# Top-k index selection: three of the seven tiles counted on ScalarE as sums of signs

### Which function is being tuned?

```python
def dsa_attend(q, q_idx, w_idx, q_pos, k, v, k_idx, k_pos, t5_d, n_sel):
    dots = jnp.einsum('bqhe,bke->bqhk', q_idx, k_idx, ...) * (D_IDX ** -0.5)
    score = jnp.einsum('bqh,bqhk->bqk', w_idx.astype(jnp.float32) * (H_IDX ** -0.5), jax.nn.relu(dots))
    score = jnp.where(chunk_visible(q_pos, k_pos), score, NEG)
    _, sel = lax.top_k(score, n_sel)
    k_sel, v_sel = take(k, sel), take(v, sel)
    ...
```

### What was edited?

ScalarE now counts the three last tiles (896, 1,024 and 544 columns) in every round: the sign function of trial minus score, summed over a row. VectorE keeps the four tiles of 384 to 768 columns and counts scores below the trial. VectorE's update of the threshold moves from a round's end to the head of the next round, where it first waits for the three sums of ScalarE. ScalarE takes a round at the end of the same step of a block; between blocks it takes its rounds after all its copies of projections and outputs. In the mask parts of the three tiles, extra operations of VectorE first repair the threshold exactly.

```diff
+ACT_TILES = [t for t in INDEX_TILES if t >= NT - 2]
+DVE_TILES = [t for t in INDEX_TILES if t not in ACT_TILES]
+def most_below(t):
+    nk = tile_spec("D", t)[3]
+    return float(nk - 2 * N_SEL[t] if t in ACT_TILES else nk - N_SEL[t])
...
@@ ScalarE, attend, at the end of a step
+                    if kind == "C":
+                        for part in select_parts(block, s):
+                            count_below(part)
...
+            def count_below(part):
+                if part >= BITS:
+                    return
+                act.wait_ge(S["trial"], part + 1)
+                for t in ACT_TILES:
+                    n = INDEX_TILES.index(t)
+                    nq, _, _, nk, _, _ = tile_spec("D", t)
+                    cols = slice(MASK_AT[t], MASK_AT[t] + nk)
+                    act.activation(sel_mask[0:nq, cols], acc_s[0:nq, cols], ACT.Sign, bias=trial[0:nq, n:n + 1].bitcast(F32), scale=-1.0,
+                                   accum_out=n_found[0:nq, n:n + 1]).then_inc(S["counted"], 1)
...
@@ ScalarE, stage_copies, after the copies of projections and outputs
+                if proj == "C":
+                    for s in ("outputs", None):
+                        for part in select_parts(nb, s):
+                            count_below(part)
...
@@ VectorE, select
-                elif part < BITS:
-                    step(dve.tensor_scalar(trial[:, :], threshold[:, :], 1 << (BITS - 1 - part), None, ALU.bitwise_xor))
+                    dve.memset(trial[:, :], 0).then_inc(S["trial"], 1)
+                elif part <= BITS:
+                    dve.wait_ge(S["counted"], len(ACT_TILES) * part)
+                    step(dve.tensor_tensor(enough[:, :], n_found[:, :], n_most[:, :], ALU.is_le))
                     settle()
+                    step(dve.copy_predicated(threshold[:, :], enough[:, :], trial[:, :]))
+                    settle()
+                    if part < BITS:
+                        dve.tensor_scalar(trial[:, :], threshold[:, :], 1 << (BITS - 1 - part), None, ALU.bitwise_xor).then_inc(S["trial"], 1)
                 if part < BITS:
-                    for n, t in enumerate(INDEX_TILES):
+                    dve.wait_ge(S["trial"], part + 1)
+                    for t in DVE_TILES:
+                        n = INDEX_TILES.index(t)
...
-                                               None, ALU.is_ge, ALU.add, accum_out=n_found[0:nq, n:n + 1]))
-                    settle()
-                    step(dve.tensor_tensor(enough[:, :], n_found[:, :], n_sel[:, :], ALU.is_ge))
-                    settle()
-                    step(dve.copy_predicated(threshold[:, :], enough[:, :], trial[:, :]))
+                                               None, ALU.is_lt, ALU.add, accum_out=n_found[0:nq, n:n + 1]))
                     settle()
                     return
...
+                if t in ACT_TILES:
+                    small = normal[0:nq, n:n + 1]
+                    step(dve.scalar_tensor_tensor(out=small, in0=th, scalar=-1.0, in1=th, op0=ALU.mult, op1=ALU.max))
+                    settle()
+                    step(dve.tensor_scalar(small, small, TINY, None, ALU.is_ge))
+                    settle()
+                    step(dve.tensor_tensor(th, th, small, ALU.mult))
+                    settle()
+                    step(dve.tensor_scalar(mask, acc, th, None, ALU.is_gt, ALU.add, accum_out=n_found[0:nq, n:n + 1]))
+                    step(dve.tensor_scalar(eq, acc, th, HUGE, ALU.is_le, ALU.mult))
+                    settle()
+                    step(dve.tensor_tensor(enough[0:nq, n:n + 1], n_found[0:nq, n:n + 1], n_sel[0:nq, n:n + 1], ALU.is_ge))
+                    step(dve.tensor_tensor_reduce(cs, eq, acc, 1.0, HUGE, ALU.add, ALU.min, above[0:nq, n:n + 1]))
+                    settle()
+                    step(dve.copy_predicated(threshold[0:nq, n:n + 1], enough[0:nq, n:n + 1], above[0:nq, n:n + 1].bitcast(I32)))
+                    settle()
```

### What did one profiled run look like?

The page is one execution under the profiler, slowest core; times in us unless marked ns, Lnnn a source line. Parts: engine busy times, 40 slices in busy tenths (PEclk is TensorE's granted clock), DMA queues, the critical chain, the costliest instruction groups (busy, mean ns, idle before and its releaser), DMA issues.

```text
span 3188.7 us, 47584 instructions
## 1 busy us (share of the span) xinstructions
PE 2968.2 (93%) x17994; PEld 2783.2 (87%) x18097; DVE 1422.7 (45%) x3335; ACT 931.5 (29%) x2279; POOL 772.9 (24%) x403
## 2 busy tenths in 40 slices
PE   7999999989999999999867787999989999999997
PEld 6999999979999999998646565788879999999995
DVE  3666544143222333224498987444562333222224
ACT  3777766131000000002522232444440000000014
POOL 2000002223333333432011111112023333433330
PEclk9999999999999999999876665999999999999998
DMA  5122122201111111110000010110011111111111
GB/s 145 49 80 62 55 59 87 74 28 47 47 46 42 44 46 39 48 51 17 12 19 17 18 31 1 28 29 28 7 32 44 44 46 39 48 51 43 42 33 55
DMA packets 209707, 138.13 MB, mean 43 GB/s; under 512 B 28082, under 2 KB 189554, under 8 KB 209586
## 3 DMA queue, kind: packets, MB, share of 16 engines
q1 hardware_dynamic: 208930, 136.27, 14.4%
q10 hardware_dynamic: 656, 0.26, 0.0%
HBM read 116.77 MB, written 19.71 MB: 43 GB/s over the span
## 4 chain that ended last, share of the span: by engine, by line
PE 79%; DVE 13%; ACT 4%; issue 2%; DMA 0%; POOL 0%; DVEq 0%; ACTq 0%; POOLq 0%
PE ps L1085 22%; PE ps L1087 21%; PE ps L1086 21%; DVE sel_mask L2073 5%; PE ps L1376 3%; PE ps L1197 3%; PE ps L1474 2%; PE ps L1355 1%; DVE Y L2249 1%; PE ps L1109 1%; PE ps L1343 1%; PE ps L1344 1%; DVE yc L2441 1%; DVE Hl L2475 1%; DVE sd L2437 1%
## 5 line engine op out<-in xcount | busy, mean ns | idle before, releaser
L1085 PE MATMUL ps<-Xh,w_hi 128*128 128x352 f32 (+3 forms) x3216 | 1057.6, 329 | 41.7 <-DVE Xl L2446 24.9
L1087 PE MATMUL ps<-Xh,w_lo 128*128 128x352 f32 (+3 forms) x3216 | 1042.7, 324 | 0.0
L1086 PE MATMUL ps<-Xl,w_hi 128*128 128x352 f32 (+3 forms) x3216 | 1042.1, 324 | 0.0
L916 POOL TENSOR_TENSOR w_hi<-w_raw,zero 128x1024 fp32r<-128x1024 f32 x154 | 292.8, 1901 | 1744.8 <-PE ps L1087 1145.7
L1085 PEld LDWEIGHTS ps<-Xh,w_hi 128*128 128x128 f32 (+1 forms) x3216 | 609.8, 190 | 48.3 <-issue 32.1
L1086 PEld LDWEIGHTS ps<-Xl,w_hi 128*128 128x128 f32 (+1 forms) x3216 | 611.0, 190 | 1.0
L1087 PEld LDWEIGHTS ps<-Xh,w_lo 128*128 128x128 f32 (+1 forms) x3216 | 609.3, 189 | 0.5
L2473 DVE TENSOR_TENSOR hid_f<-ps,gate_s 128x352 f32<-128x352 f32 x132 | 69.2, 524 | 770.6 <-PE ps L1087 770.6
L918 POOL TENSOR_TENSOR w_lo<-w_raw,w_hi 128x1024 fp32r<-128x1024 f32 x154 | 375.0, 2435 | 12.1
L1085 PE MATMUL ps<-Hh,w_hi 128*128 128x352 f32 x1056 | 343.5, 325 | 9.7 <-DVE Hl L2475 9.7
L1087 PE MATMUL ps<-Hh,w_lo 128*128 128x352 f32 x1056 | 341.2, 323 | 0.0
(11 more groups left out here) (231 smaller groups left out, 3667.3 us busy)
## 6 DMA issues: line engine op xcount, KB each, us to landing
w_raw<-in_w_ffn_in_dram SPq DMA_DIRECT2D x176, 256.0 KB, 3.1
w_raw<-in_w_ffn_out_dram SPq DMA_DIRECT2D x88, 256.0 KB, 2.8
w_raw<-in_w_in_even_dram SPq DMA_DIRECT2D x48, 256.0 KB, 3.3
w_raw<-in_w_in_odd_dram SPq DMA_DIRECT2D x26, 256.0 KB, 3.5
x_in<-in_x_prompt_dram SPq DMA_DIRECT2D x8, 512.0 KB, 9.1
w_raw<-in_w_out_even_dram SPq DMA_DIRECT2D x16, 256.0 KB, 3.2
w_raw<-in_w_out_odd_dram SPq DMA_DIRECT2D x16, 256.0 KB, 3.2
out_dram<-Y SPq DMA_DIRECT2D x8, 512.0 KB, 2.7
```

The source lines that it names most:

```text
L916: pool.tensor_tensor(view(WH[w][:, :]), raw, zeros, ALU.add).then_inc(S["w_split"], 1)
L1085: pe.matmul(out, wh, hi, start=first, stop=False)
L1086: pe.matmul(out, wh, lo, start=False, stop=False)
L1087: return pe.matmul(out, wl, hi, start=False, stop=last)
```

### How long did it take before?

| what | value |
|---|---|
| median of 3 runs | 3189.47 us |
| span of the profiled execution | 3188.7 us |
| TensorE, VectorE, ScalarE busy | 2968.2, 1422.7, 931.5 us |
| chain of waits, share of line 2073 (the counts) | 5% |
| first block of mixer C, 1650 to 1700: TensorE, VectorE, ScalarE busy | 42.76, 42.33, 20.25 us of 50 |
| granted TensorE clock in that stretch | 0.53 of full speed |
| last of six rounds in C0 ends, first score reduction starts | 1646.3 us |
| activation table load in mixer C | 1, of 1283 ns |

### What did the forecast say?

VectorE's counts were taken to lie on the chain of waits, with TensorE binding almost as tightly inside a block. The terms -15 + 4 + 1 - 5 + 11 = -4 gave 3185 us, range 3168 to 3197.

### Faster or slower?

The edit hardly moved the run time (+0.34%).

The changed kernel takes 3201.15 us (median of 6 runs, 3198.07 to 3204.35) against 3190.58 us for the kernel before (6 runs, 3187.47 to 3192.79): a ratio of 1.0034, with a 95% interval of 1.0023 to 1.0046. It is 10.6 us slower, outside the predicted range.

A forecast was written before the change was run, and what follows sets the result against it.

The forecast's parts named there:

- 15 us saved in three attention blocks: In three blocks, mostly at their first tiles: TensorE waits less for VectorE's score reductions, 5 us each, minus 15.
- 4 lost at the start: Before the first block: ScalarE counts only after its last projection copy, rounds become serial, value copies come after: plus 4 us.
- 1 lost and 5 won at waits between blocks: Waits before output projections: the 19.4 us one is rebuilt behind a ScalarE copy, plus 1; the other two give back about 5.
- 11 lost to the repair of the threshold: In the last block: a second count, two passes and tiny operations for each of three tiles, near 4 us each: plus 11.
- The relief of VectorE: In the counting rounds beside four blocks: some 3 us a round leave VectorE, 96 us in all, little of it on the path.
- The premise: Inside a block: TensorE, at a granted clock of 0.53 and busy 42.76 of 50 us, binds almost as tightly.
- The slow side that was named: In the blocks: sign needs its own table, two 1.28 us loads a round make ScalarE the bound; time near 3225 us.
- ScalarE's count: 2.6 us estimated: In each counting round: ScalarE's passes over its three tiles were estimated to take 2.6 us.
- its way further down: In the blocks: TensorE, less often kept waiting, might be granted its full clock, for about 3160 us.

### Why was the prediction wrong?

The forecast was 3185 us, 4 us faster, as the sum of five terms: 15 us saved in three attention blocks, 4 lost at the start, 1 lost and 5 won at waits between blocks, and 11 lost to the repair of the threshold. The change made the kernel 10.6 us slower, 3201.15 us; the stretch of the trace that it touches became 13.0 us longer. The gap of 17 us between -4 and 13.0 is 15.9 us in the three blocks and 3.6 between blocks, less 2.5 by which the repair cost less than forecast.

**The main cause.** The extra operations that repair the threshold, once for each of the three tiles, stand on VectorE in the last attention block, two of the three between score reductions that TensorE waits for. They lengthened that block from 56.4 to 64.9 us. Put alone into the kernel before, they made it 11.2 us slower (ratio 1.0034, 1.0021 to 1.0046), as much as the whole change. This cost had been foreseen, as 11 us. VectorE did spend 10.8 us on it (3.83, 4.16 and 2.83), but the third repair stands behind the last score reduction, and TensorE's wait grew by 8.0 us, the block by 8.5. It became the outcome because the saving that was to outweigh it did not come.

**The step that failed: 15 us saved inside three blocks.** They took 55.5, 57.3 and 56.8 us before and 55.4, 57.4 and 57.7 after, so nothing was saved. The relief of VectorE was sized nearly right: in these blocks TensorE's wait for the score reductions fell from 30.0 to 16.3 us. What the sum had wrong is the price of the move on ScalarE. The prediction said that the counts would stand ahead of the probability copies that feed TensorE, but gave this no price: TensorE's wait for these copies rose from 0.5 to 13.7 us. With the counts cut to two columns, in the same places, the three blocks took 50.5, 53.3 and 53.0 us, 12.8 us less than before; the whole counts took back all of it.

**Why the pairs of tiles gave little.** The premise was right: inside a block TensorE, at its lower clock level of 1.2 GHz (granted 0.50), binds almost as tightly as VectorE. A pair of tiles in the middle of a block, two steps with one counting round, took 11.00 us before, with TensorE busy for 10.33, and 10.97 after. With ScalarE's counts cut to two columns the pair took 10.27 us and TensorE was busy through all of it. That is the floor in this kernel, and 2.9 us less work for VectorE cannot go below it; the counts, standing ahead of the probability copies, took back 0.70 us of the 0.73 that could be had.

**What was won at the first tiles was lost at the last.** The prediction put most of the 15 us at a block's first tiles. Only 4.8 of the 13.7 us by which TensorE's wait for the score reductions fell were there (5.8, 7.1 and 7.0 us before, 2.9, 6.1 and 6.1 after), so that the sum of the relief came near 15 us was in part luck. In the first block the lead did come: the first output copy stood 9.5 us behind the block's first reduction, 12.5 before. In the second and third it was 12.3 and 12.2 us, 13.2 before both times. But the count of the step behind the last full tile goes before that tile's probability copies, and TensorE, which has no scores left to compute, waited 3.0 us for them in each of the three blocks, 0.2 before. With each count held until the next step's copies were done, the three blocks took 53.3, 54.8 and 55.0 us.

**The 4 us for the first rounds: right, and for the reason given.** The six rounds ahead of the first block can start on ScalarE only behind its last projection copy, and the time from there to the first score reduction rose from 19.8 to 23.9 us. Counted on VectorE alone, these rounds gave 19.3 us.

**The waits between blocks: 1 us lost and 5 won were forecast, 0.3 lost and 1.0 won were measured.** From the end of a block to the first addition of its output projection the kernel took 16.3, 43.3 and 13.4 us before and 15.3, 43.6 and 13.4 after. The forecast put the loss at the second of these places and the 5 us at the other two. The 5 us assumed that VectorE's earlier rounds hold up the addition. At the third place it is the mask part on VectorE just ahead of the addition (1912.53 to 1917.04 in the changed kernel), and that still runs there.

**The slow side that was named did not happen.** It was two table loads a round for the sign function. The mixer has one load of 1,283 ns, before and after the change, so sign and exponential were served without a switch. The Trainium skill, page "ScalarE: Activation LUTs", section "Table sets: the hidden batching unit", says that cheap functions sit in every set and names relu, copy, identity and abs; sign is not among those named, so the page leaves the question open, and the one load of the trace answers it.

**ScalarE's count: 2.6 us estimated, 2.9 measured** (1.03, 1.14 and 0.73 us for 896, 1,024 and 544 columns in the first round). The same page's "Rules for kernel authors" gives about 0.3 us and 0.83 ns an element, an estimate of 1.04, 1.15 and 0.75 us; this trace agrees to 0.02 us.

With the repair left out, the first six rounds counted on VectorE alone and each of ScalarE's counts held behind the next step's copies, all three together, the touched stretch was 6.0 us shorter than before and the kernel took 0.9987 (0.9978 to 0.9996) of the time before: 4.8 us faster. So moving the counts has a gain, but it is a twentieth of the 94.6 us that left VectorE, and it comes only without the operations that make the threshold exact. One number is left open: with the repair alone left out of the changed kernel the trace showed the 8.5 us, and the execution traced took 3193.41 us, but the median of 8 runs was 3198.12. The five slower of these executions had a lower mean granted clock (0.941 to 0.943 against 0.944 and 0.945); why is not shown.

### What carries over to other kernels?

Before work is moved off an engine, add up the other engines' work in one period of the steady loop, at the clock granted there: what the period has above the largest of these sums is all that can be won in the steady part, here 0.73 of 11.0 us. Ask then what the moved work stands in front of on its new engine, at the loop's end as well as in its middle. And price the fix-up that makes the cheaper method exact as new work on the path, in the stage in which it runs: here it cost 8.5 us a launch, more than the 6.0 us of the stretch that were left as gain once everything that the move cost was undone.

### What did the runs show of the hardware?

TensorE stayed at its lower clock level although the records show it busy without a gap. With ScalarE's counts cut down, it was busy for 10.27 of 10.27 us in a pair of tiles, with matrix products and transposes, and the granted clock was 0.50; the same was granted in the pairs with gaps. Elsewhere a stretch without gaps had the higher level: from 800 to 1200 us of the kernel before, TensorE was busy for 397.10 of 400 us and the granted clock was 1.00. What decides between the two levels no run here shows. The prediction had named a full clock in the blocks as its way further down; closing the gaps did not bring it.

Three passes of the sign function with a sum over the row took ScalarE 2.90 us by their records, for 896, 1,024 and 544 columns. Six such rounds ran ahead of the one table load of the mixer C (1646.51 us, 1,283 ns) and 26 behind it, among the exponentials, without a further load.
